# Two blocks of a transformer on one core: the last projection tile of the first mixer moved between the levels of the recurrence's inverse, and the modulation sums of the feed-forwards redistributed

## The chip, the core and the metric

The kernel runs on one core of one Trainium2 chip. The time is the device time of one execution in microseconds (us); lower is better. The engines named here are TensorE (PE, its weight loads PEld), VectorE (DVE), ScalarE (ACT), GpSimd (POOL) and SyncE (SP), which issues most DMAs. ACT issues DMAs too (ACTq): they stand in ACT's own queue, in order with its other instructions.

## The reference, cut to what matters

The input is 256 tokens of width 1024, float32. Two blocks of two layers follow each other.

In the first block a layer is: `z = rms_norm(h) @ w_in` (2840 columns), three mixers on parts of z, `h + mixed @ w_out`, then a feed-forward (layer 0: one SwiGLU of width 2816; layer 1: 8 experts of which each token uses 2), then a gated addition of `p` (called "ple"). The three mixers are a spatial gating, a recurrence with a decaying state (RWKV), and an attention with compressed blocks. The attention's columns of z are q (512), a pair of keys and values to be compressed (256), then k0, v0, k1, v1 (128 each) and 24 gates. In chunks of 64 tokens the recurrence needs the inverse of a unit triangular matrix for each head; the kernel builds it by doubling, in levels.

In the second block a layer is `mod = silu(c) @ ada_w[l] + ada_b[l]`, six vectors that shift, scale and gate, four mixers between modulated norms (one is a causal convolution over 31 tokens), and a SwiGLU feed-forward.

`mod` depends on `c` alone. The kernel computes it during the first block and the first layer of the second: `ada_w` is cut into 96 chunks of 128x1024 (512 KB each), 48 for each layer, and each is multiplied with the row silu(c) and summed by one VectorE instruction, "a sum".

## The kernel before, in words

The work of each engine is written out as one list by hand, in functions such as `pe_mixers1(l)`, `act_mixers1(l)`, `dve_mixers1(l)` and `sp_mixers1(l)`; nothing reorders it. An engine waits for named semaphores (`wait_ge`), and whatever stands behind the waiting instruction in its list waits too. The order of the program is: first mixer of layer 0 (`mix0`), feed-forward `ffn0`, `ple0`, `mix1`, the experts, `ple1`, then `mixb0`, `ffnb0`, `mixb1`, `ffnb1`.

**Projection.** `w_in` is read in eight tiles of 384 columns (`pe_win(s, t, i, ...)`, t the tile, i one of the two halves of the tokens; the last tile, 7, has 152 columns). Each half is 8 matmuls, each seen in the trace as two records, into PSUM bank 0 or 1, and ACT copies the bank to z with `z(t, i)`. The tiles' weights alternate between slots 0 and 1 of the ring. Tile 7 holds v1 and the gates before.

**The inverse.** For level n: `dve_rw_level` masks, `pe_rw_lx` multiplies (32 records of 64x64), ACT copies, `pe_rw_xlx` multiplies (64 records), `dve_rw_inverse` subtracts. Attention steps stand between them; `pe_at_turn_k` transposes the keys that `dve_at_rotate_k` has rotated, `pe_rw_solve` uses the finished inverse. `pe_at_values(l, u)` is the first use of v.

**Feed-forward.** After a first pair of blocks, ten pairs of 256 columns go through a product form with seven products instead of eight (`pe_ff_pair`), then eleven pairs of rows through the same form down (`pe_ff_down(s, p, n)`). For n=6 PE needs the sums of the hidden values and of the weights, four small and four large VectorE instructions (`dve_ff_hid_sums`, `dve_ff_down_sums`; "the down-sums of p"). The last three p are grouped by n: all n=1, all n=2, all n=6 and so on. Between them stand the modulation sums: `ADA_PAIRS` gives how many in each of the ten up pairs, and what is left is done one after each p of the down loop.

**Modulation chunks.** `ADA_PARTS` says how many chunks belong to which stretch. Each stretch has a few places in memory that take turns (`ADA_TURNS`; "wa" has two, "mix" three, "mixb" five). `act_ada_load(n)` first waits until the sum of the chunk that was in its place is done, then issues the DMA, on ACT's queue. In `dve_mixers1(1)` all "mix" sums stand before `dve_rw_mix(1, 0, 0)` and all "wa" sums before `dve_rw_wa(1)`, which adds the decay's base; PE's running sum of the decays (`pe_rw_cum`) follows from it through one sigmoid and one multiply. In `dve_mixers2(0)` the first nine "mixb" sums stand before `dve_cf_gate`, and PE turns the result in `pe_cf_turn`, between two halves of tile 2; then `act_cf_turn` copies and the convolution (`dve_cf_conv`) runs on VectorE.

`ada_mem`, 3072 columns, holds two of the places and, in its last third, the row silu(c).

Of the kernel before, what the change touches and what calls it, by code (L numbers as in the profile page):

```python
# [235 lines left out]
def build(nc, d):  # L236
# [60 lines left out]
    def slot(n):  # L297
        return ring[:, n, :]

    ROWS_SLOT, SMALL_SLOT = 2, 3  # L300
    WIN1 = [0, 1, 0, 1, 0, 1, 0, 1]
    KC_SLOT, VC_SLOT, WOUT1 = 0, 1, [0, 1, SMALL_SLOT]
# [19 lines left out]
    def turn(b, col, src):  # L322
        return pe(T.transpose, ps[:, b, col:col + P], src, C("ident"))
# [128 lines left out]


    def pe_win(s, t, i, where, width, parts=(0, 1)):

        pe.part("win")
        n = min(COLS, width - t * COLS)
        w = slot(where[t])[:, 0:KD * n].rearrange("p (k n) -> p k n", k=KD)
        b = (2 * t + i) % 2
        halves = (s, t) == ("mix0", 0)  # L460
        if 0 in parts:
            if i == 0 and not halves:
                pe.wait_ge(f"{s}.win{t}")
            if t:
                pe.wait_ge(f"{s}.z{t - 1}{i}")
        for part in parts:
            if i == 0 and halves:
                pe.wait_ge(f"{s}.win{t}.{part}")
            if (s[:4], t, i, part) == ("mixb", 0, 1, 0):
                pe.wait_ge(f"{s}.first{i}")  # L470
            elif t == 0:
                pe.wait_ge(f"{s}.xt{i}{part}")
            for k in range(4 * part, 4 * part + 4):
                if (s[:4], t, i, k) == ("mixb", 0, 1, 1):
                    pe.wait_ge(f"{s}.xt{i}0")
                mm(ps[:, b, 0:n], xt[:, k, i * P:(i + 1) * P], w[:, k, :], k == 0, k == KD - 1)
        if 1 in parts:
            pe.then_inc(f"{s}.proj{t}{i}")
# [230 lines left out]
    def act_at_gates(l):  # L709
        act.part("at")  # L710
        act.wait_ge(f"mix{l}.z71")
        act(S.activation, at_gt, z1[:, :, ZC + 1280:ZC + 1304], ACT.Sigmoid).then_inc(f"at.gates{l}")

# [18 lines left out]
    def dve_at_rotate_k(l):  # L732
        dve.part("at")
        dve.wait_ge(f"mix{l}.z61", "rope.ready0")
        for at in (ZC + 768, ZC + 1024):
            k_ = heads(z1[:, :, at:at + P], 2)
            dve_rotate(k_, k_, 2, 8, cos1, sin1, at_tmp)
        dve.then_inc(f"at.krotated{l}")
# [6 lines left out]
    def pe_at_turn_k(l):  # L745
        pe.part("at")
        pe.wait_ge(f"at.krotated{l}", f"at.rawT{l}1")
        for ty in range(2):
            for i in range(NT):
                turn(6, (2 * ty + i) * P, z1[:, i, ZC + 768 + 256 * ty:ZC + 896 + 256 * ty])  # L750
        pe.then_inc(f"at.k{l}")
# [19 lines left out]
    def pe_at_turn_pairs(l, i):  # L771
        pe.part("at")
        pe.wait_ge(f"at.pairs{l}", f"at.rotT{l}{i}")
        for a in range(4):
            turn(6 + i, a * P, at_dup[:, i, a].rearrange("p b d -> p (b d)"))
        pe.then_inc(f"at.turned{l}{i}")
# [218 lines left out]
    def pe_at_values(l, u):  # L995

        pe.part("at")
        ty, i, js, n = at_unit(u)
        pe.wait_ge(f"at.pt{l}{u}", f"mix{l}.z7{i}")
        vat = ZC + 896 + 256 * ty  # L1000
        w = len(js) * P
        for st in range(i + 1):
            for g in range(2):
                mm(ps[64 * g:64 * g + 64, i, js[0] * P:js[0] * P + w], z1[:, st, vat + g * HD:vat + (g + 1) * HD],
                   at_pt[:, u % 2, g, st * w:(st + 1) * w], (u, st) == (0, 0), (u, st) == (5, 1))
        pe.then_inc(f"at.values{l}{u}")
# [423 lines left out]
    def dve_rw_finish(l):  # L1430
# [23 lines left out]
                 "mixb": ("own0", "own1", "sums0", "sums1", "sums2")}  # L1454
    ADA_PAIRS = (3, 2, 3, 2, 3, 2, 3, 2, 3, 2)
    ADA_PARTS = ([(0, "ff", sum(ADA_PAIRS) + 8), (0, "mix", 11), (0, "wa", 4)],
                 [(1, "mixb", 14), (1, "ff", sum(ADA_PAIRS) + 9)])
    ada_spot, ada_before, ada_of = [], [], {}
# [1838 lines left out]
    def pe_mixers1(l):  # L3297
        s = f"mix{l}"

        def win(t, i, parts=(0, 1)):  # L3300
            pe_win(s, t, i, WIN1, DIN1, parts)
# [49 lines left out]
        win(6, 1, (1,))  # L3351
        win(7, 0)
        win(7, 1)
        pe_rw_lx(l, 1)
        pe_at_turn_k(l)
        pe_rw_xlx(l, 1)
        pe_at_turn_q(l, 0, "rot")
        pe_at_turn_q(l, 1, "rot")
        pe_rw_lx(l, 2)
        pe_at_turn_pairs(l, 0)  # L3360
        pe_rw_xlx(l, 2)
        pe_at_turn_pairs(l, 1)
        pe_rw_lx(l, 3)
        pe_at_scores(l, 0, f"at.x2{l}0", f"at.x2{l}1")
# [5 lines left out]
        pe_rw_xlx(l, 4)  # L3370
        pe_at_compressed(l)
        pe_rw_lx(l, 5)
        pe_rw_xlx(l, 5)
        pe_rw_hv(l)
        pe_rw_solve(l)
        pe_at_turn_w(l, 0, f"at.masked{l}1")
# [42 lines left out]
    def act_mixers1(l):  # L3419
        s = f"mix{l}"  # L3420

        def z(t, i):
            act_z(s, t, i, z1, DIN1, True)
        if l == 0:
            act.part("norm")
            act_root_table()
            for i in range(NT):
                act_norm(s, i, "x{i}")
        ada = iter([] if l == 0 else ada_of[0, "mix"])

        def load_ada(count):
            for n in itertools.islice(ada, count):
                act_ada_load(n)
        load_ada(3)
        z(0, 0)
# [10 lines left out]
        z(1, 1)  # L3446
        load_ada(2)
        z(2, 0)
# [27 lines left out]
        z(6, 1)  # L3476
        z(7, 0)
        act_at_q(l, 1, "raw")
        z(7, 1)
        act_rw_lx(l, 1)  # L3480
# [5 lines left out]
        act_at_pairs(l, 0)  # L3486
        act_at_pairs(l, 1)
        act_rw_lx(l, 3)
        act_at_cmp_pre(l)
# [5 lines left out]
        act_at_compressed(l)  # L3495
        act_rw_hv(l)
        act_at_exp(l, 1)
        act_at_pt(l, 0)
# [116 lines left out]
    def sp_mixers1(l, free):  # L3615
# [3 lines left out]
        def win(t):  # L3619
            n = KD * min(COLS, DIN1 - t * COLS)  # L3620
            sp.load(slot(WIN1[t])[:, 0:n], d["w_in"][l, t, :, 0:n], f"slot{WIN1[t]}", f"{s}.win{t}")
        for t in range(l == 0, 2):
            sp.wait_ge(*free[t])
            win(t)
        if l == 0:
# [8 lines left out]
                f"slot{SMALL_SLOT}", f"small{l}")  # L3634
        for t in range(2, TILES1):
            sp.wait_ge(f"{s}.proj{t - 2}1")
            win(t)
        for tag, where, t in (("kc", KC_SLOT, 6), ("vc", VC_SLOT, 7)):
            sp.wait_ge(f"{s}.proj{t}1")
            sp.load(slot(where)[:, 0:2048], d[f"{tag}_w1"][l], f"slot{where}", f"{tag}{l}")  # L3640
# [72 lines left out]
    def act_mixers2(l):  # L3713
# [23 lines left out]
        load_ada(2)  # L3737
        z(1, 0)
        z(1, 1)
        act_cf_gate(l)  # L3740
# [36 lines left out]
    def dve_mixers2(l):  # L3777
# [10 lines left out]
        if l == 0:  # L3788
            for n in ada_of[1, "mixb"][:9]:
                dve_ada_sum(n)  # L3790
# [27 lines left out]
        if l == 0:  # L3818
            for n in ada_of[1, "mixb"][9:]:
                dve_ada_sum(n)  # L3820
# [131 lines left out]
    def act_first():  # L3952
# [5 lines left out]
        act_norm("ple0", 0)  # L3958
        act_norm("ple0", 1, es=(1, 0))
        act.part("ple")  # L3960
        act_ple_table()
# [217 lines left out]
def lay_out(a):  # L4179
# [5 lines left out]
    gates = w_in[:, :, zc + 1280:].reshape(2, D, 2, 4, 3).transpose(0, 1, 4, 3, 2).reshape(2, D, 24)  # L4185
    w_in = np.concatenate([w_in[:, :, 512:zc], w_in[:, :, :512], q, w_in[:, :, zc + 512:zc + 1280], gates], axis=2)
    w_out = a["w_out"]
# [63 lines left out]
```

## Time and profile before

| | us |
|---|---|
| median of 3 runs | 2098.94 |
| lowest, highest | 2095.93, 2100.38 |
| the profiled execution's own time | 2097.74 |
| its span, first to last instruction | 2096.3 |
| mean granted clock of TensorE | 0.989 |

The span is what the trace covers; the execution's own time has 1.4 us more around it. All times of the trace are us from the span's start. A row of the timeline gives start, duration, engine, line (a helper's, the same for all), operation, what is written and read, shapes and how many instructions were merged into it; in brackets stands how long the engine was idle before it, and who ended that. The first mixer of layer 0 ends near 205, its inverse lies at 98 to 137; `ffn0` ends near 416, the first mixer of layer 1 runs from 455 to 655, `mixb0` from 1410 to 1540, `ffnb0` to 1750.

### The profile page before, as it was taken

What the parts mean: (1) busy time and instruction counts of PE and PEld (TensorE: products, weight loads), DVE (VectorE), ACT (ScalarE), POOL (GpSimd) and SP (SyncE); (2) the same over time, 40 slices, a digit from 0 to 9 for tenths busy, and PEclk for the clock granted to TensorE, in tenths of its full rate; (3) what the DMA queues carried; (4) which work ended last, traced back from release to release, by engine and by line L of the source; (5) the groups of instructions that cost most, each with busy time, mean ns of one, the idle gap of its engine ahead of it and who ended that gap; (6) DMA issues with size and microseconds to landing.
All of it is one profiled execution on the core that took longest, in us unless ns stands there. A gap on an engine that the chain in (4) does not pass through costs nothing.

```text
span 2096.3 us, 31499 instructions
## 1 busy us (share of the span) xinstructions
PE 2018.8 (96%) x13197; PEld 1200.8 (57%) x13197; DVE 976.0 (47%) x1755; ACT 414.8 (20%) x917; POOL 60.7 (3%) x63
## 2 busy tenths in 40 slices
PE   8988999999988999999999999999999999999997
PEld 5674997465754433322333233265679944669973
DVE  2664898735663100000000000046769984847676
ACT  2454100032453000100101001042420002331001
POOL 0021000000110000000000000100000000000000
PEclk9999999999999999999999999999999999999999
DMA  6231977246224999999999999946377734445430
GB/s 240 77 129 80 366 280 279 106 176 232 80 106 159 400 425 412 416 424 411 424 412 424 424 424 423 384 152 251 118 290 280 280 127 154 140 171 221 162 141 30
DMA packets 70613, 536.02 MB, mean 256 GB/s; under 512 B 10112, under 2 KB 10624, under 8 KB 28384
## 3 DMA queue, kind: packets, MB, share of 16 engines
q1 hardware_dynamic: 53824, 474.28, 56.5%
q10 hardware_dynamic: 13968, 50.86, 6.4%
q0 software_dynamic: 2672, 8.78, 1.2%
q8 instruction: 107, 1.75, 0.3%
q14 instruction: 42, 0.34, 0.0%
HBM read 528.25 MB, written 7.75 MB: 256 GB/s over the span
## 4 chain that ended last, share of the span: by engine, by line
PE 68%; DVE 21%; DMA 6%; ACT 3%; issue 2%; DVEq 0%; ACTq 0%; SPq 0%
PE ps L91 68%; DVE ring L91 14%; DMA ring<-in_moe 6%; DVE transposed L91 2%; ACT ring L91 2%; DVE ada_chunks L91 1%; DVE stat L91 1%; DVE natural L91 1%; DVE z L91 1%; DVE gates L91 0%; ACT L91 0%; ACT natural L91 0%; ACT z L91 0%; DVE residual L91 0%; DVEq L75 0%
## 5 line engine op out<-in xcount | busy, mean ns | idle before, releaser
L91 PE MATMUL ps<-ring 128*32 128x512 f32 (+8 forms) x5968 | 879.5, 444 | 33.8 <-DVE ring L91 15.3
L91 PEld LDWEIGHTS ps<-ring 128*128 128x128 f32 (+4 forms) x5968 | 469.9, 152 | 377.3 <-issue 337.3
L91 PE MATMUL ps<-ring,transposed 128*128 128x384 f32 (+4 forms) x1408 | 470.6, 490 | 3.3 <-ACT transposed L91 2.0
L91 PEld LDWEIGHTS ps<-ring,transposed 128*128 128x128 f32 x1408 | 260.1, 191 | 185.8 <-issue 63.4
L91 PE MATMUL ps<-ring,z 128*32 128x512 f32 (+4 forms) x1718 | 327.7, 581 | 0.3 <-ACT z L91 0.3
L91 DVE TENSOR_TENSOR z<-z,ps 128x256 f32<-128x256 f32 (+4 forms) x80 | 34.6, 433 | 623.3 <-ACT z L91 602.1
L91 DVE TENSOR_TENSOR ring<-ring 128x512 f32<-128x512 f32 (+3 forms) x320 | 275.9, 862 | 17.3 <-ACT ring L91 0.8
L91 PEld LDWEIGHTS ps<-ring,z 128*32 128x32 f32 (+3 forms) x1718 | 110.7, 129 | 195.3 <-issue 192.6
L91 PE MATMUL ps<-natural,ring 128*128 128x128 f32 (+1 forms) x1472 | 174.6, 275 | 1.4 <-DVE natural L91 1.4
L91 PEld LDWEIGHTS ps<-natural,ring 128*128 128x128 f32 x1472 | 169.6, 192 | 2.1 <-DVE natural L91 1.9
L91 ACT COPY z<-ps 128x256 f32<-128x256 f32 (+6 forms) x112 | 46.9, 419 | 504.5 <-PE ps L91 498.3
L91 DVE TENSOR_TENSOR transposed<-transposed,ps 128x512 f32<-128x512 f32 (+1 forms) x120 | 74.5, 621 | 44.8 <-PE ps L91 36.1
L91 ACT ACTIVATE z<-transposed 128x512 f32<-128x512 f32 x30 | 18.9, 630 | 333.7 <-DVE transposed L91 333.7
L91 ACT ACT_TABLE_LOAD x59 | 75.7, 1283 | 14.8 <-issue 11.3
L91 ACT ACTIVATE z<-ps 128x256 f32<-128x256 f32 (+2 forms) x67 | 25.0, 373 | 215.6 <-PE ps L91 210.1
L91 DVE SCALAR_TENSOR_TENSOR ring<-ring,ada_chunks 128x1024 f32<-128x1024 f32 x51 | 62.5, 1225 | 8.2 <-DMA ring<-in_ada 2.7
L91 DVE SCALAR_TENSOR_TENSOR ring<-ring 128x256 f32<-128x256 f32 (+2 forms) x126 | 59.4, 472 | 4.5
L91 DVE SCALAR_TENSOR_TENSOR ada_chunks<-ada_chunks 128x1024 f32<-128x1024 f32 x42 | 51.5, 1225 | 16.4 <-DMA ada_chunks<-in_ada 12.7
L91 ACT COPY transposed<-ps 128x256 f32<-128x256 f32 (+1 forms) x55 | 23.3, 424 | 179.6 <-PE ps L91 176.4
L91 ACT COPY ring<-ps 128x512 f32<-128x512 f32 (+4 forms) x80 | 41.5, 518 | 82.2 <-PE ps L91 76.5
L91 PEld LDWEIGHTS ps<-constants,z 128*128 128x128 f32 (+1 forms) x263 | 26.8, 146 | 49.8 <-issue 46.4
L91 ACT ACTIVATE natural<-residual 128x512 f32<-128x512 f32 (+2 forms) x52 | 31.0, 597 | 105.7 <-DVE residual L91 98.5
(165 smaller groups left out, 1096.8 us busy)
## 6 DMA issues: line engine op xcount, KB each, us to landing
ring<-in_moe SPq DMA_DIRECT2D x87, 2048.0 KB, 20.2
ring<-in_moe SPq DMA_DIRECT2D x90, 1024.0 KB, 18.8
ring<-in_ffn_up SPq DMA_DIRECT2D x66, 1024.0 KB, 7.0
ring<-in_w_in SPq DMA_DIRECT2D x25, 1536.0 KB, 7.3
ring<-in_ffn_down SPq DMA_DIRECT2D x33, 1024.0 KB, 6.9
ring<-in_ada ACTq DMA_DIRECT2D x51, 512.0 KB, 6.0
ada_chunks<-in_ada ACTq DMA_DIRECT2D x42, 512.0 KB, 5.9
ring<-in_w_out SPq DMA_DIRECT2D x12, 1536.0 KB, 7.6
```

Source lines behind the costliest of these rows:

```text
L91: self.ins = None if self.book.counting else op(*args, **kw)
```

## The change

Four parts.

1. The columns of `w_in` are ordered k0, k1, gates, v0, v1 instead of k0, v0, k1, v1, gates. Tile 7 then holds the last columns of v0 and all of v1, and only `pe_at_values` needs it.
2. Tile 7's weights go to `ada_mem` instead of slot 1; in layer 1 their load waits for the last "wa" sum. The compression weights "vc" are loaded ahead of "kc", behind tile 5.
3. On PE, `win(7, 0)` and `win(7, 1)`, which stood together ahead of the first level, become four parts of 4 matmuls: half 1 before levels 2 and 3, half 0 before level 5 and before the solve. ACT's copies move with them.
4. The modulation: the last up pair takes 3 sums instead of 2; the down loop of `ffn0` has 5 sums left instead of 8, that of `ffnb0` 6 instead of 9. "mix" has 12 chunks instead of 11, "wa" 5 instead of 4, "mixb" 16 instead of 14, of which 11 instead of 9 are summed before `dve_cf_gate`. Two "mix" chunks are asked for in `ple0`, and three instead of two before `z(2, 0)`.

```diff
-    WIN1 = [0, 1, 0, 1, 0, 1, 0, 1]
+    WIN1 = [0, 1, 0, 1, 0, 1, 0, None]
...
+    def win_tile(where, t):
+        return ada_mem if where[t] is None else slot(where[t])
...
     def act_at_gates(l):
         act.part("at")
-        act.wait_ge(f"mix{l}.z71")
-        act(S.activation, at_gt, z1[:, :, ZC + 1280:ZC + 1304], ACT.Sigmoid).then_inc(f"at.gates{l}")
+        act.wait_ge(f"mix{l}.z61")
+        act(S.activation, at_gt, z1[:, :, ZC + 1024:ZC + 1048], ACT.Sigmoid).then_inc(f"at.gates{l}")
...
-    ADA_PAIRS = (3, 2, 3, 2, 3, 2, 3, 2, 3, 2)
-    ADA_PARTS = ([(0, "ff", sum(ADA_PAIRS) + 8), (0, "mix", 11), (0, "wa", 4)],
-                 [(1, "mixb", 14), (1, "ff", sum(ADA_PAIRS) + 9)])
+    ADA_PAIRS = (3, 2, 3, 2, 3, 2, 3, 2, 3, 3)
+    ADA_PARTS = ([(0, "ff", sum(ADA_PAIRS) + 5), (0, "mix", 12), (0, "wa", 5)],
+                 [(1, "mixb", 16), (1, "ff", sum(ADA_PAIRS) + 6)])
...
         win(6, 1, (1,))
-        win(7, 0)
-        win(7, 1)
         pe_rw_lx(l, 1)
         pe_at_turn_k(l)
         pe_rw_xlx(l, 1)
         pe_at_turn_q(l, 0, "rot")
         pe_at_turn_q(l, 1, "rot")
+        win(7, 1, (0,))
         pe_rw_lx(l, 2)
         pe_at_turn_pairs(l, 0)
         pe_rw_xlx(l, 2)
         pe_at_turn_pairs(l, 1)
+        win(7, 1, (1,))
         pe_rw_lx(l, 3)
...
         pe_at_compressed(l)
+        win(7, 0, (0,))
         pe_rw_lx(l, 5)
         pe_rw_xlx(l, 5)
         pe_rw_hv(l)
+        win(7, 0, (1,))
         pe_rw_solve(l)
...
-        ada = iter([] if l == 0 else ada_of[0, "mix"])
+        ada = iter([] if l == 0 else ada_of[0, "mix"][2:])
...
-        load_ada(3)
+        load_ada(1)
         z(0, 0)
         load_ada(2)
         z(0, 1)
...
         z(1, 1)
-        load_ada(2)
+        load_ada(3)
         z(2, 0)
...
-        z(7, 0)
         act_at_q(l, 1, "raw")
-        z(7, 1)
...
         act_at_pairs(l, 1)
+        z(7, 1)
         act_rw_lx(l, 3)
...
         act_rw_hv(l)
+        z(7, 0)
         act_at_exp(l, 1)
...
-        for t in range(2, TILES1):
+        for t in range(2, TILES1 - 1):
             sp.wait_ge(f"{s}.proj{t - 2}1")
             win(t)
-        for tag, where, t in (("kc", KC_SLOT, 6), ("vc", VC_SLOT, 7)):
+        if l == 1:
+            sp.wait_ge(f"ada.sum{ada_of[0, 'wa'][-1]}")
+        win(TILES1 - 1)
+        for tag, where, t in (("vc", VC_SLOT, 5), ("kc", KC_SLOT, 6)):
...
         z(1, 0)
+        load_ada(2)
         z(1, 1)
         act_cf_gate(l)
...
-            for n in ada_of[1, "mixb"][:9]:
+            for n in ada_of[1, "mixb"][:11]:
                 dve_ada_sum(n)
         dve_cf_gate(l)
...
+        for n in ada_of[0, "mix"][:2]:
+            act_ada_load(n)
+        act.part("ple")
         act_ple_table()
         act_ple(0, 0)
...
-    w_in = np.concatenate([w_in[:, :, 512:zc], w_in[:, :, :512], q, w_in[:, :, zc + 512:zc + 1280], gates], axis=2)
+    pairs, k0, v0, k1, v1 = (w_in[:, :, zc + at:zc + at + n] for at, n in ((512, 256), (768, P), (896, P), (1024, P), (1152, P)))
+    w_in = np.concatenate([w_in[:, :, 512:zc], w_in[:, :, :512], q, pairs, k0, k1, gates, v0, v1], axis=2)
```

The other lines follow from these: the places of k and v in z, and which of the two halves waits for the tile's load.

## Rows read from the trace of the kernel before

**Rows 1.** The page's busy times: us, share of the span, instructions.
```profile
PE 2018.8 (96%) x13197; PEld 1200.8 (57%) x13197; DVE 976.0 (47%) x1755; ACT 414.8 (20%) x917; POOL 60.7 (3%) x63
```

**Rows 2.** Timeline of PE, inverse of layer 0.
```profile
99.73 6.98 PE L91 MATMUL ps<-ring,transposed 128*128 128x384 f32 x40
106.64 1.15 PE L91 MATMUL ps<-gates 64*64 64x64 f32 x32
107.72 0.66 PE L91 MATMUL ps<-constants,z 128*128 128x128 f32 x4
...
112.64 1.15 PE L91 MATMUL ps<-gates 64*64 64x64 f32 x32 [1.22 <-DVE gates L91]
...
136.42 0.76 PE L91 MATMUL ps<-z,gates 64*64 64x128 f32 x10 [1.55 <-ACT z L91]
```

**Rows 3.** Groups by form, PE, 99 to 107 us: busy, mean ns, idle before.
```profile
L91 PE MATMUL ps<-ring,transposed 128*128 128x152 f32 x32 | 4.3, 293 | 0.0
```

**Rows 4.** Timeline of DVE, layer 0: rotation of q first, rotation of k last.
```profile
99.68 1.27 DVE L91 TENSOR_TENSOR ring<-z,rope 128x128 f32<-128x128 f32 x4
...
106.69 0.42 DVE L91 TENSOR_TENSOR z<-ring 128x32 f32<-128x32 f32 x2
```

**Rows 5.** Timeline of PE, down part of `ffn0` and of `ffnb0`.
```profile
355.20 3.60 PE L91 MATMUL ps<-ring 128*128 128x512 f32 x8
...
405.16 10.52 PE L91 MATMUL ps<-ring 128*128 128x512 f32 x20 [2.58 <-DVE ring L91]
...
1688.74 3.60 PE L91 MATMUL ps<-ring 128*128 128x512 f32 x8
...
1739.06 1.52 PE L91 MATMUL ps<-ring 128*128 128x512 f32 x3 [2.95 <-DVE ring L91]
```

**Rows 6.** Timeline of DVE in the same stretches.
```profile
352.01 2.87 DVE L91 TENSOR_TENSOR ring<-ring 128x512 f32<-128x512 f32 x4
...
395.08 1.23 DVE L91 SCALAR_TENSOR_TENSOR ring<-ring,ada_chunks 128x1024 f32<-128x1024 f32 x1
...
402.14 2.87 DVE L91 TENSOR_TENSOR ring<-ring 128x512 f32<-128x512 f32 x4
...
1684.94 2.87 DVE L91 TENSOR_TENSOR ring<-ring 128x512 f32<-128x512 f32 x4
...
1736.05 2.87 DVE L91 TENSOR_TENSOR ring<-ring 128x512 f32<-128x512 f32 x4
```

**Rows 7.** Windows: us, busy of PE, PEld, DVE, ACT, POOL; granted clock, DMA share, GB/s.
```profile
406.23:409.64 3.41, 3.41 (x6) 1.33 (x5) 1.01 (x2) 1.02 (x3) 0.00 (x0) 0.50 1.02 429
...
1737.40:1740.80 3.40, 1.74 (x4) 0.87 (x5) 2.56 (x9) 0.00 (x0) 0.00 (x0) 1.00 0.98 366
```

**Rows 8.** Timeline of DVE, layer 1: ninth "mix" sum, third "wa" sum, the decay's base.
```profile
486.01 1.23 DVE L91 SCALAR_TENSOR_TENSOR z<-z,ada_chunks 128x1024 f32<-128x1024 f32 x1 [4.82 <-DMA z<-in_ada]
...
510.93 1.23 DVE L91 SCALAR_TENSOR_TENSOR ada_chunks<-ada_chunks 128x1024 f32<-128x1024 f32 x1 [5.42 <-DMA ada_chunks<-in_ada]
...
513.60 1.49 DVE L91 TENSOR_TENSOR ring<-ps,ring 128x512 f32<-128x512 f32 x2
```

**Rows 9.** DMA issues at 464.1, 467.2 and 505.9 us: KB, us to landing.
```profile
ada_chunks<-in_ada ACTq DMA_DIRECT2D x1, 512.0 KB, 3.2
...
z<-in_ada ACTq DMA_DIRECT2D x1, 512.0 KB, 10.1
...
ada_chunks<-in_ada ACTq DMA_DIRECT2D x1, 512.0 KB, 5.0
```

**Rows 10.** Timeline of PE, layer 1, the running sum of the decays.
```profile
516.69 1.13 PE L91 MATMUL ps<-ring,constants 128*128 128x256 f32 x4
```

**Rows 11.** Timeline of PE and of ACT, `mixb0`, from the convolution's turn.
```profile
1442.48 0.65 PE L91 MATMUL ps<-constants,ring 128*128 128x128 f32 x4 [0.50 <-DVE ring L91]
...
1490.88 0.65 PE L91 MATMUL ps<-constants,ring 128*128 128x128 f32 x4 [1.47 <-DVE ring L91]
...
1445.22 0.59 ACT L91 COPY ring<-ps 128x512 f32<-128x512 f32 x1 [2.73 <-issue]
```

More of the change, by code:

```diff
@@ L457, in pe_win @@
         n = min(COLS, width - t * COLS)
-        w = slot(where[t])[:, 0:KD * n].rearrange("p (k n) -> p k n", k=KD)
+        w = win_tile(where, t)[:, 0:KD * n].rearrange("p (k n) -> p k n", k=KD)
         b = (2 * t + i) % 2
@@ L461, in pe_win @@
         if 0 in parts:
-            if i == 0 and not halves:
+            if i == (s[:4] != "mixb" and t == TILES1 - 1) and not halves:
                 pe.wait_ge(f"{s}.win{t}")
@@ L734, in dve_at_rotate_k @@
         dve.wait_ge(f"mix{l}.z61", "rope.ready0")
-        for at in (ZC + 768, ZC + 1024):
+        for at in (ZC + 768, ZC + 896):
             k_ = heads(z1[:, :, at:at + P], 2)
@@ L749, in pe_at_turn_k @@
             for i in range(NT):
-                turn(6, (2 * ty + i) * P, z1[:, i, ZC + 768 + 256 * ty:ZC + 896 + 256 * ty])
+                turn(6, (2 * ty + i) * P, z1[:, i, ZC + 768 + P * ty:ZC + 896 + P * ty])
         pe.then_inc(f"at.k{l}")
@@ L999, in pe_at_values @@
         pe.wait_ge(f"at.pt{l}{u}", f"mix{l}.z7{i}")
-        vat = ZC + 896 + 256 * ty
+        vat = ZC + 1048 + P * ty
         w = len(js) * P
@@ L3620, in win @@
             n = KD * min(COLS, DIN1 - t * COLS)
-            sp.load(slot(WIN1[t])[:, 0:n], d["w_in"][l, t, :, 0:n], f"slot{WIN1[t]}", f"{s}.win{t}")
+            sp.load(win_tile(WIN1, t)[:, 0:n], d["w_in"][l, t, :, 0:n], "last_win" if WIN1[t] is None else f"slot{WIN1[t]}", f"{s}.win{t}")
         for t in range(l == 0, 2):
@@ L3818, in dve_mixers2 @@
         if l == 0:
-            for n in ada_of[1, "mixb"][9:]:
+            for n in ada_of[1, "mixb"][11:]:
                 dve_ada_sum(n)
```

## The prediction

> **What bounds the kernel now.** I read the page first. TensorE is busy for 96% of the span [rows 1], so an edit can gain only where TensorE stands idle, and idle time that nobody ends sooner gains nothing. What PE idles is the rest, 77 us, and most of it lies outside this change. The timeline of PE, with what ended each gap, gives the places: in each first mixer some gaps between the levels of the inverse, of which the first and the last are 1.22 and 1.55 us [rows 2]; and one gap near the end of each of two feed-forwards, 2.58 and 2.95 us, ended by VectorE [rows 5]. Against these I laid the timelines of DVE and ACT and the issues of the ACT queue, since the change moves modulation chunks ("sums") from two feed-forwards into three stretches of mixers.
>
> **Tile 7 in four parts.** The work of PE stays the same: 32 records of 128x152, 4.3 us [rows 3], and they end where the first level's product starts, at 106.64 [rows 2], so they began at about 102.3. Taken out, that product (1.15 us) can begin at 102.3 and ends at 103.4. The next instruction in PE's order is the turn of the keys, and it waits for the rotated keys. VectorE works without a real pause from 99.68 to 107.11 at the rotation of q, the pairs, the clearing and the rotation of k [rows 4]; nothing in that chain needed tile 7 (k moves within tile 6, same shapes). So the turn moves only from 107.72 to about 107.17, 0.55 us, and PE now idles 3.8 us from 103.4. The parts, about 1.05 us each, then go into four gaps before level 2, level 3, level 5 and the solve; two gaps are just filled to the end (about 0.1 us over). ACT copies part i=0 before the exponentials of unit 1, which takes 0.4 us of a gain that would be 0.45. I take **-0.35 us a layer, -0.7 in all**. The bounds: nothing, or the whole 4.3 us a layer if the DVE chain were not last. The gates now wait for tile 6, and the second compression weights load earlier; both were done long before they are used, so nothing. The load of tile 7 into the chunk memory is hidden in layer 0 (it starts earlier than before); in layer 1 it waits for the last sum of "wa", which ends some 35 us before the tile's use now.
>
> **The tails of the feed-forwards.** One sum costs DVE 1.34 us (two of them fill 510.93 to 513.60 [rows 8]; one stands at 395.08 in the tail [rows 6]). In the first feed-forward the last down-sums end at 402.14+2.87=405.01 and PE starts 0.15 later [rows 5, 6]. The change drops three sums of the tail and puts one more into pair 10, net 2.7 us earlier: 402.3. But the extra one sits ahead of the down-sums of p=1, which end at 354.88 while PE wants them at 355.20 [rows 5, 6]: they come at 356.2, and PE stalls 1.16 us there. PE then reaches the place of the old gap 1.16 us later than it did (402.4, now 403.6), with the sums ready. Gain 405.16-403.57=1.6. In the other feed-forward the slack is larger: sums at 1687.81+1.34 plus 0.14, PE wants 1688.74, stall 0.55; the gap was up to 1739.06, PE would now start at 1736.5, gain 2.6. **Together -4.2 us** (bounds -5.5 if the stalls at p=1 don't come, -2.8 if another 1.3 us of sums is late). The loads of the projections that wait for the last sum get earlier; PE did not wait for them.
>
> **The clock after a gap.** In the window 406.23 to 409.64, right behind the 2.58 us gap, the granted clock is 0.50, so PE lost 1.7 us; behind the 2.95 us gap it is 1.00 [rows 7]. So such a gap brings the half clock (1.2 GHz) some times and not others. With the first gap away I count **-1.7 us**. The Trainium skill ("TensorE: Matmul & The Clock Gate", "Why this matters for your kernels") says that gaps between bursts of matmuls drop the rate; here that speaks against the change, because it makes three longer gaps than it removes; taken as a law it would also have slowed the stretch after 1739, and the trace does not show that. The three new gaps are 3.8 us in each of two mixers and some 4 in the third (below). A stretch at half clock costs at most the same 1.7; in the inverse part of it falls on waiting. I take 0.9, 0.9 and 1.6: **+3.4 us** (bounds 0 and 5.1).
>
> **Chunks in layer 1's first mixer.** The sums of "wa" stand ahead of the step that adds the decays (513.60), for which PE waits at once: its running sum starts at 516.69, behind one multiply [rows 8, 10]. Two places in memory take turns, so the load of the new fifth chunk waits for the sum of the third, on ACT's queue, ahead of the copies of tile 4 and of the lora input. Before, DVE had waited 5.42 us for the third chunk, to 510.93 [rows 8]. Now: third sum 1.3, a DMA, fifth sum 1.34, instead of two sums, 2.67. A DMA of a chunk takes 3.2 us alone and 5.0 at this very place [rows 9]; at this hour the queue is quiet, so I take 3.4 and get +3.4. The new twelfth "mix" chunk adds to it: its load waits for the sum that starts at 486.01 [rows 8], and the copy of tile 2 stands behind it on ACT, about 0.7 us late for PE by my estimate; the chunk should land before 495, and the delay of the mixing steps is then taken up by DVE's waits. **+4.1 us** (bounds +3.2 and +5.7; with a chunk that takes 10.1 us as one did beside a weight load [rows 9], +3.5 more).
>
> **Chunks in the second block's first mixer.** Eleven sums instead of nine stand ahead of the gate of the convolution. PE had already waited 0.50 us there for DVE, to 1442.48 [rows 11], and its turn stands between two projections, so it comes at least 2x1.34=2.7 us later, and some 4 if the eleventh chunk is late. Some is given back: the convolution began only when ACT had copied at 1445.22, 2.73 us held by its own DMA issues, and PE had 1.47 us of waiting at 1490.88 and 0.4 just before [rows 11]. Between 2.7-1.9=0.8 and, with a chunk that comes another 2.4 us late, 5.1-1.9=3.2 I take **+2.2 us**.
>
> **Sum**: -0.7 -4.2 -1.7 +3.4 +4.1 +2.2 = +3.1 us. The profiled execution took 2097.74 (span 2096.3 and 1.4 around it), 1.2 below the median 2098.94. 2097.74+3.1+1.2 gives **2102.0 us**. This measurement tells 0.2%, 4.2 us: below 2094.7 is faster, above 2103.1 slower.
>
> **Rivals.**
> *The forecast*, gain at the tails, given back to the two queues of chunks: 0.50, of which 0.12 lie above 2103.1.
> *A late chunk*: the twelfth chunk takes 10.1 us beside the weight load, the fifth 5.0, or the other block pays its upper bound of 3.2: 2102.0 plus 3.5, or 1.6, or 1.0, or all of them: 2103 to 2108, slower. For it: DVE already waited for DMAs at 486.01 and 510.93 [rows 8]. Against: the fifth meets an empty queue. 0.25.
> *No half clock from the new gaps*: 2102.0-3.4=2098.6, no change. For it the 1.00 behind 2.95 us, against it that these gaps are longer. 0.12, with 0.04 of it below 2094.7.
> *The other sign: no wait for the fifth chunk.* If the chunks are in place when DVE reaches them, or DVE's own slack takes the sums, the 4.1 and the 2.2 fall away, and with them the third gap's 1.6 of half clock: 2102.0-7.9=2094.1. It decides at DVE's start of the decay step: it must stay at 513.6 or so. Against it, the load can't be issued before the third sum. 0.08.
> *The tile's parts save all they move*: 4.3 us a layer instead of 0.35, and no 3.8 us gap: 2102.0-7.9-1.8=2092.3, faster. It needs the keys rotated by 103.5, and they were at 107.1 [rows 4]. 0.05.
>
> Faster 0.15 (0.04+0.08 and most of the last), slower 0.37 (0.25+0.12), no change the rest, 0.48. The range takes in the late chunk and the quiet clock with the low bounds: 2095.5 to 2108.
>
> **What would show it.** In the trace after: a gap of PE of some 3.8 us ahead of the turn of the keys, ended by DVE, in both layers, and none before level 2; no gap of 2.6 to 3 us in the grouped part of the two feed-forwards, but one of about 1.2 and 0.5 at p=1; in layer 1, DVE waiting for DMA twice among five "wa" sums, and PE idle some 2.5 us ahead of the lora products and 1 ahead of the running sum; in the second block a PE gap of 3 to 5 us at the convolution's turn. I am wrong if the five sums take no second round trip, or if the rotated keys come earlier than 7 us behind the first inverse.

## The result, and the profile after

The changed kernel takes 2103.22 us (median of 16 runs, 2100.98 to 2106.42), the kernel before, on the same chip, 2097.98 us (16 runs, 2094.08 to 2102.04). The ratio is 1.0023, 95% interval 1.0014 to 1.0032: slower, by 4.8 us by the ratio, just past the 0.2% that tell it from no change. The forecast was 2102.0. The profiled execution took 2101.63 us with a span of 2100.2, 3.9 more than the span before.

The page's busy times of the changed kernel, beside [rows 1]:

```profile
PE 2024.5 (96%) x13197; PEld 1206.6 (57%) x13197; DVE 975.7 (46%) x1755; ACT 414.4 (20%) x917; POOL 60.1 (3%) x63
```

The instructions are as many as before, yet PE is busy 5.7 us longer. The same matmuls ran slower: the change lengthened stretches at the lower clock.

The timeline of PE, inverse of layer 0, the lines that answer to [rows 2]:

```profile
102.04 1.15 PE L91 MATMUL ps<-gates 64*64 64x64 f32 x32
106.69 1.11 PE L91 MATMUL ps<-constants,z 128*128 128x128 f32 x4 [3.50 <-DVE z L91]
107.73 3.68 PE L91 MATMUL ps<-gates 64*64 64x64 f32 x64
111.34 1.50 PE L91 MATMUL ps<-constants,z 128*128 128x128 f32 x8
112.67 1.20 PE L91 MATMUL ps<-ada_chunks,transposed 128*128 128x152 f32 x8
113.80 1.15 PE L91 MATMUL ps<-gates 64*64 64x64 f32 x32
```

A gap of 3.50 us ahead of the turn of the keys, ended by VectorE; then four keys in 1.11 us, not 0.66, and 64 products in 3.68 us, in a place where they took 2.08 before. The gap of 1.22 us ahead of level 2 is filled by the tile's part. The timeline of DVE there, beside [rows 4]: the rotation of the queries, the pairs, four clearings and a fifth, then the rotation of the keys. No pause in it is longer than 0.17 us.

```profile
99.21 1.27 DVE L91 TENSOR_TENSOR ring<-z,rope 128x128 f32<-128x128 f32 x4
...
101.24 0.89 DVE L91 COPY ring<-z 128x512 f32<-128x512 f32 x2
102.25 0.92 DVE L91 MEMSET ring<- 128x64 f32 x4
103.34 0.48 DVE L91 MEMSET ring<- 128x512 f32 x1 [0.17 <-DVE ring L91]
103.96 0.87 DVE L91 TENSOR_TENSOR ring<-z,rope 128x32 f32<-128x32 f32 x4
...
106.22 0.42 DVE L91 TENSOR_TENSOR z<-ring 128x32 f32<-128x32 f32 x2
```

Windows of the changed kernel; the granted clock is the third number from the end. The first lies in the inverse of layer 0, the second is the window of [rows 7], the third holds layer 1's "wa" sums, the fourth its inverse, the last the convolution's turn in `mixb0`:

```profile
104.00:112.00 8.00, 5.31 (x71) 4.87 (x72) 4.17 (x15) 2.45 (x4) 4.13 (x5) 0.59 0.29 119
406.23:409.64 3.41, 3.41 (x9) 1.52 (x8) 0.69 (x1) 0.00 (x0) 0.00 (x0) 1.00 0.00 0
510.00:517.00 7.00, 5.62 (x12) 2.98 (x13) 3.69 (x7) 2.29 (x4) 0.00 (x0) 0.76 0.23 75
553.00:560.00 7.00, 6.30 (x78) 5.85 (x79) 3.43 (x7) 2.60 (x4) 5.04 (x5) 0.55 0.07 25
1445.00:1455.00 10.00, 7.18 (x16) 4.37 (x17) 7.09 (x15) 0.59 (x1) 0.00 (x0) 0.57 0.61 244
```

The half clock (0.50, 1.2 GHz) left the first feed-forward's tail and came to four other places; the window of layer 1's "wa" sums is one that the forecast did not have. In the kernel before, all but the second of these windows stood at 1.00.

The timeline of PE in the two feed-forwards, beside [rows 5]: a short gap at p=1, and the groups of 24 with nothing ahead of them.

```profile
356.90 3.67 PE L91 MATMUL ps<-ring 128*128 128x512 f32 x8 [0.87 <-DVE ring L91]
...
1695.73 3.67 PE L91 MATMUL ps<-ring 128*128 128x512 f32 x8 [0.74 <-DVE ring L91]
...
1741.30 10.46 PE L91 MATMUL ps<-ring 128*128 128x512 f32 x24
```

Layer 1, the timeline of DVE from the third "wa" sum, beside [rows 8], and the timeline of PE, beside [rows 10]:

```profile
508.37 1.23 DVE L91 SCALAR_TENSOR_TENSOR ada_chunks<-ada_chunks 128x1024 f32<-128x1024 f32 x1 [5.35 <-DMA ada_chunks<-in_ada]
...
512.92 1.23 DVE L91 SCALAR_TENSOR_TENSOR ada_chunks<-ada_chunks 128x1024 f32<-128x1024 f32 x1 [1.98 <-DMA ada_chunks<-in_ada]
...
514.26 1.49 DVE L91 TENSOR_TENSOR ring<-ps,ring 128x512 f32<-128x512 f32 x2
```

```profile
511.38 4.54 PE L91 MATMUL ps<-ring 128*128 128x512 f32 x8 [2.46 <-ACT ring L91]
...
518.34 1.03 PE L91 MATMUL ps<-ring,constants 128*128 128x256 f32 x4
```

The fifth sum makes the second round trip: its DMA took 3.3 us, for which the forecast had 3.4. PE's wait of 2.46 us ahead of the products of the lora input is followed by the half clock: eight of them take 4.54 us, where they took 2.74 before.

`mixb0`, the timelines of PE and of DVE, beside [rows 11]:

```profile
1447.82 1.12 PE L91 MATMUL ps<-constants,ring 128*128 128x128 f32 x4 [6.85 <-DVE ring L91]
1448.72 23.25 PE L91 MATMUL ps<-ring,transposed 128*128 128x384 f32 x64
...
1496.97 0.66 PE L91 MATMUL ps<-constants,ring 128*128 128x128 f32 x4
```

```profile
1443.52 1.23 DVE L91 SCALAR_TENSOR_TENSOR ring<-ring,ada_chunks 128x1024 f32<-128x1024 f32 x1 [2.63 <-DMA ring<-in_ada]
...
1445.73 1.23 DVE L91 SCALAR_TENSOR_TENSOR ada_chunks<-ada_chunks 128x1024 f32<-128x1024 f32 x1 [0.98 <-DMA ada_chunks<-in_ada]
```

Both new chunks came late. From the issues of DMA, the tenth and the eleventh chunk (us to landing is last):

```profile
ring<-in_ada ACTq DMA_DIRECT2D x1, 512.0 KB, 9.3
...
ada_chunks<-in_ada ACTq DMA_DIRECT2D x1, 512.0 KB, 8.8
```

**Where the 3.9 us are.** I split the span at rows of PE that every kernel here has: the first transform of the inverse in layer 0, the transform behind the solve, the turn behind the first feed-forward, the running sum, the same transform in layer 1, the first group of 62 in `mixb0`, the turn at [rows 11]'s 1490.88, the close of the last feed-forward. Each stage is a difference of two starts, in us, of one execution:

| stage | before | after | difference | forecast |
|---|---|---|---|---|
| inverse and solve, layer 0 | 40.62 | 42.62 | +2.00 | +0.55 |
| to the turn behind `ffn0` | 277.20 | 272.93 | -4.27 | -3.3 |
| to the running sum, layer 1 | 101.18 | 105.57 | +4.39 | +4.1 |
| to behind the solve, layer 1 | 69.90 | 68.54 | -1.36 | +0.55 |
| to the 62 of `mixb0` | 835.13 | 833.83 | -1.30 | 0 |
| `mixb0` to 1490.88's turn | 69.16 | 76.26 | +7.10 | +3.8 |
| to the close of `ffnb0` | 258.56 | 256.34 | -2.22 | -2.6 |

The two ends add -0.44. The forecast's column adds to 3.1, the trace to 3.9. A stage that an edit hardly touches moves too: the one to the 62 of `mixb0` took from 833.83 to 836.50 us in the twelve traces of this document, so its -1.30 is no finding.

### The profile page after: what moved, and what is told of

The parts are those of the page before. It is cut to its first block, busy times and chain, and to the rows that moved or that the text cites. A ratio compares the mean times of both kernels' runs of the same rounds, so it can differ in the third digit from the quotient of the medians.

```text
span 2100.2 us, 31499 instructions
## 1 busy us (share of the span) xinstructions
PE 2024.5 (96%) x13197; PEld 1206.6 (57%) x13197; DVE 975.7 (46%) x1755; ACT 414.4 (20%) x917; POOL 60.1 (3%) x63
## 4 chain that ended last, share of the span: by engine, by line
PE 73%; DVE 15%; DMA 6%; ACT 3%; issue 2%; DVEq 0%; SPq 0%; ACTq 0%
PE ps L91 73%; DVE ring L91 9%; DMA ring<-in_moe 5%; DVE transposed L91 2%; ACT ring L91 2%; DMA ada_chunks<-in_ada 1%; DVE ada_chunks L91 1%; DVE stat L91 1%; DVE natural L91 1%; DVE z L91 1%; ACT natural L91 0%; ACT L91 0%; ACT z L91 0%; DVE residual L91 0%; DVE gates L91 0%
## 5 line engine op out<-in xcount | busy, mean ns | idle before, releaser
L91 PE MATMUL ps<-ring,transposed 128*128 128x384 f32 (+3 forms) x1344 | 463.7, 501 | 3.3 <-ACT transposed L91 2.0
L91 PEld LDWEIGHTS ps<-ring,transposed 128*128 128x128 f32 x1344 | 252.6, 191 | 185.8 <-issue 65.0
L91 PE MATMUL ps<-constants,z 128*128 128x128 f32 (+1 forms) x263 | 44.2, 295 | 7.3 <-DVE z L91 7.0
```

The source lines that it names most:

```text
L91: self.ins = None if self.book.counting else op(*args, **kw)
```

## The experiments

Each kernel was timed in five rounds; those of one group ran on one chip beside the kernel before. The changed kernel was in none of the groups. Where a median is set against its 2103.22 us, the two come from different sessions; the ratios to the kernel before are the safer comparison (1.0023, 1.0014 to 1.0032, for the change).

### First group: which part costs what

Before: 2097.93 us (33 runs).

**e1_tile_only**: the tile's four parts without the moved chunks. Against the changed kernel:

```diff
-    ADA_PAIRS = (3, 2, 3, 2, 3, 2, 3, 2, 3, 3)
-    ADA_PARTS = ([(0, "ff", sum(ADA_PAIRS) + 5), (0, "mix", 12), (0, "wa", 5)],
-                 [(1, "mixb", 16), (1, "ff", sum(ADA_PAIRS) + 6)])
+    ADA_PAIRS = (3, 2, 3, 2, 3, 2, 3, 2, 3, 2)
+    ADA_PARTS = ([(0, "ff", sum(ADA_PAIRS) + 8), (0, "mix", 11), (0, "wa", 4)],
+                 [(1, "mixb", 14), (1, "ff", sum(ADA_PAIRS) + 9)])
...
```

The places of the loads, and the nine sums ahead of the convolution's gate, go back with them.

> Parts 1 to 3 of the change alone (tile 7 late and in four parts), all modulation chunks as before. My theory (the rotated keys set the pace, so the parts save only about 0.4 us a layer, and the new 3.5 us gap brings the half clock): 0 to +3.5 us against before, and a PE gap of 3.4 to 3.8 us ahead of the turn of the keys in both layers, ended by VectorE. Rival (the tile's parts save all 4.3 us a layer, and the loss comes from the chunks alone): -8 us. Second rival (a neutral move, the clock stays full): -0.7 us.

**e2_chunks_only**: the reverse, the kernel before with these three lines and the places of the loads as changed.

> Part 4 of the change alone (the modulation chunks), tile 7 as before. My theory (tails of the two feed-forwards gain 4.2 us and up to 1.7 of half clock, the fifth wa chunk costs 4.1, the two more mixb chunks cost about 7 with the half clock behind their gap): +2 to +6 us against before, the gap at the convolution's turn 5 to 7 us long. Rival (the loss of the change comes from the tile's parts): -4 to -6 us. The two parts are far apart in the program, so with the tile alone the differences should add up to that of the whole change, about +4.8.

Measured: tile alone 2099.44 us (12 runs), ratio 1.0013 (1.0 to 1.0026); chunks alone 2101.13 us (12 runs), 1.0015 (1.0007 to 1.0024). By the ratios the tile costs 2.7 us and the chunks 3.1, by the medians 1.5 and 3.2; the ratios add to 5.9, and the whole change measured 4.8, within the intervals. The gaps ahead of the keys in the first are 3.49 and 3.46 us, as expected; the gap at the convolution's turn in the second is 7.82 us, longer than the 5 to 7 expected. In the traces the stage of layer 0's inverse is 43.51 us with the tile alone and 40.62 with the chunks alone, 40.62 before: its cost is wholly the tile's. `mixb0`'s stage is 69.18 with the tile alone and 76.71 with the chunks alone, so that cost is wholly the chunks'.

**e3_mixb_as_before** and **e4_four_wa**: the change with one group of chunks put back.

```diff
-                 [(1, "mixb", 16), (1, "ff", sum(ADA_PAIRS) + 6)])
+                 [(1, "mixb", 14), (1, "ff", sum(ADA_PAIRS) + 8)])
...
```

The later load and the sums ahead of the gate go back too.

> The whole change, but mixb has 14 chunks with 9 sums ahead of the gate, as before, and the tail of ffnb0 keeps 8 sums instead of 6. My theory: the 6.85 us gap at the convolution's turn shrinks to 0.5 and the half clock behind it goes, 7 us less at the end of that mixer; two sums more in the tail of ffnb0 (2.7 us) bring back 2.5 us of its gap. Net 4 to 5 us faster than the change, so about the time of before, -1 to +1.5 us. Rival (the gap is slack that the convolution on VectorE would have cost anyway): the change's own +4.8, or +7 with the tail's loss.

```diff
-    ADA_PARTS = ([(0, "ff", sum(ADA_PAIRS) + 5), (0, "mix", 12), (0, "wa", 5)],
+    ADA_PARTS = ([(0, "ff", sum(ADA_PAIRS) + 6), (0, "mix", 12), (0, "wa", 4)],
```

> The whole change, but wa has 4 chunks, as before, and the tail of ffn0 6 sums instead of 5. My theory: the second wait for a DMA among the wa sums goes, PE's 2.46 us gap ahead of the lora products with it, 4 us less at the running sum of the decays; the tail of ffn0 has its last down-sums 1.3 us later, at about the time that PE wants them, so nothing is lost there. 3.5 to 4 us faster than the change, +0.5 to +1.5 us against before. Rival (the decays are not on the path, PE's work behind them has slack): +4.8, as the change.

Measured: `mixb` put back 2101.26 us (10 runs), ratio 1.0013 (1.0 to 1.0026); four "wa" sums 2098.98 us (12 runs), 1.0008 (0.9997 to 1.0019). Without the fifth sum the stage to the running sum is 101.54 us, where the change has 105.57 and the kernel before 101.18: it cost 4.0 us in these two traces, and the twelfth "mix" chunk nothing that matters. (Over all traces the stage is 101.18 to 103.17 us with four "wa" sums and 105.22 to 106.13 with five.) And a tail of 6 sums in `ffn0` closed the gap of 2.58 us as fully as one of 5. With `mixb` put back, `mixb0`'s stage is 69.54 and the last feed-forward's 258.51, 6.7 back and 2.2 lost: -4.5 by the trace, but -2.0 by the medians, with intervals that overlap. The expectation, -1 to +1.5 us against before, was missed: it is 2.7 by the ratio, and the gap at the turn shrank to 1.40 us, not 0.5. The place is certain, its size in a mean execution is not.

### Second group: what the tile's move costs, and a remedy

Before: 2098.12 us (35 runs).

**e5_clear_later**: VectorE clears behind the rotation of the keys.

```diff
         dve.then_inc(f"at.pairs{l}")
+
+    def dve_at_clear(l):
+        dve.part("at")
         dve(V.memset, at_blk.rearrange("p v n g b -> p (v n g) b")[:, :, 15:16], 0.0)
...
         dve_at_rotate_k(l)
+        dve_at_clear(l)
```

> The changed kernel with one edit: VectorE's five clearings of the attention's buffers (1.6 us with their gap, at 102.25 to 103.82 of layer 0) come behind the rotation of the keys, not ahead of it. Theory: once the tile is gone from its place, VectorE's chain (rotate the queries, copy the pairs, clear, rotate the keys) is what TensorE's turn of the keys waits for, so the turn starts up to 1.1 us earlier (the keys' projection is copied out at 102.7, the rotation started at 103.96): about 8.4 us behind the first inverse's matmuls, not 9.5, in both layers, and the gap falls from 3.5 to about 2.4 us; 1 to 4 us less than the changed kernel, depending on whether the half clock stays away: 2099 to 2102. Rival: the gap is there because of what TensorE itself has left out, and something else (the copy of the queries, ScalarE's order) holds the turn: the turn stays at 9.5 us and the time at 2103.

**e6_tile_in_gap**: the tile's second token half in one piece in the gap.

```diff
         pe_rw_lx(l, 1)
+        win(7, 1)
         pe_at_turn_k(l)
...
-        win(7, 1, (0,))
         pe_rw_lx(l, 2)
         pe_at_turn_pairs(l, 0)
         pe_rw_xlx(l, 2)
         pe_at_turn_pairs(l, 1)
-        win(7, 1, (1,))
```

> The changed kernel with the tile's second token half (two parts, 2.4 us) in one piece ahead of the turn of the keys, in TensorE's gap of 3.5 us, and not in two pieces behind it. Theory: the gap and the half clock behind it are what the tile's move cost; the half fills 2.4 us of the gap, the inverse's first products run in 2.1 us again where the change took 3.7, and the places that it leaves lie in the recurrence's chain, so they close up in part: 1.5 to 3 us a layer, 3 to 6 in all, 2097 to 2100. Rival: the levels wait on VectorE and ScalarE in any case, so that TensorE's work may stand anywhere: no more than 1 us off 2103.

Measured: clearing later 2100.20 us (12 runs), ratio 1.0 (0.9989 to 1.001), 3.0 less than the change by the medians and 4.8 by the ratios; the half in the gap 2098.30 us (12 runs), 0.9997 (0.9989 to 1.0006), 4.9 less by the medians and 5.5 by the ratios, and level with the kernel before, though it still holds the costly chunks. Neither interval meets the change's. The timelines of PE, first with the clearing later, then with the half in the gap:

```profile
105.46 1.11 PE L91 MATMUL ps<-constants,z 128*128 128x128 f32 x4 [2.30 <-DVE z L91]
106.51 3.11 PE L91 MATMUL ps<-gates 64*64 64x64 f32 x64
```

```profile
103.26 2.33 PE L91 MATMUL ps<-ada_chunks,transposed 128*128 128x152 f32 x16
106.83 0.66 PE L91 MATMUL ps<-constants,z 128*128 128x128 f32 x4 [1.24 <-DVE z L91]
107.41 2.08 PE L91 MATMUL ps<-gates 64*64 64x64 f32 x64
...
111.01 1.15 PE L91 MATMUL ps<-gates 64*64 64x64 f32 x32 [0.49 <-DVE gates L91]
```

With the clearing later the gap is 1.2 us shorter, as VectorE's chain says; the half clock came all the same but ended sooner. With the gap filled the turn comes no earlier (9.47 us behind the first transform; 9.47 in the change), and all that is won is won behind it: the products take 2.08 us again. Layer 1 shows the same, a gap of 1.20 us and 2.08 us. Layer 0's inverse takes 40.22 and 39.42 us, against 42.62 in the change and 40.62 before.

**e7_tile_gap_few_chunks**: both edits, with 12, 4 and 14 sums and tails of 6 and 8. **e8_chunks_where_hidden**: the kernel before with these counts, and the loads in `ple0` and of `mix1` placed for twelve "mix" chunks.

```diff
-    ADA_PARTS = ([(0, "ff", sum(ADA_PAIRS) + 5), (0, "mix", 12), (0, "wa", 5)],
-                 [(1, "mixb", 16), (1, "ff", sum(ADA_PAIRS) + 6)])
+    ADA_PARTS = ([(0, "ff", sum(ADA_PAIRS) + 6), (0, "mix", 12), (0, "wa", 4)],
+                 [(1, "mixb", 14), (1, "ff", sum(ADA_PAIRS) + 8)])
```

> The two edits above together, with the modulation sums where they were found hidden: 12 in layer 1's mixer, 4 (not 5) at its second place, 14 (not 16) in the second mixer of layer 0, 26 and 6 in the first feed-forward, 26 and 8 in the later one. Theory: the terms add: the fifth sum gives back 3 to 4 us, the two in the second mixer 7 with 2 to 3 lost again at the last feed-forward's tail, the tile 3 to 5: 2092 to 2096, faster than both kernels. Rival: the inverse's gaps move the rest about, and what one place gains the next loses: 2098, as before.

> The kernel before, its tile where it was, with the same counts of modulation sums as the run above (12, 4, 14; 26 and 6, 26 and 8). Theory: only the first feed-forward's tail changes: its gap of 2.58 us and the half clock behind it go, 4 us, and 0.4 comes back in layer 1: about 2094.5, 3.5 under before. Rival: the extra sum in the last pair and the twelfth in layer 1 eat it: 2097 to 2098.

Measured: 2096.97 us (12 runs), ratio 0.9991 (0.9981 to 1.0001), and 2096.21 us (12 runs), 0.9988 (0.9976 to 0.9999). Both missed what I expected of them. (The trace of e8 has a half clock at two places behind waits of 1.47 and 2.33 us, and its execution, 2099.34 us, was 3.1 above the median.) With both edits the turn comes at 8.28 us, early enough, but the clearings now stand in front of VectorE's work on the next products (timeline of PE):

```profile
106.46 0.66 PE L91 MATMUL ps<-constants,z 128*128 128x128 f32 x4
107.05 2.08 PE L91 MATMUL ps<-gates 64*64 64x64 f32 x64
...
112.27 1.15 PE L91 MATMUL ps<-gates 64*64 64x64 f32 x32 [2.12 <-DVE gates L91]
```

and the stage is 40.77 us, 1.35 more than with the half in the gap alone. Of that, 0.44 us is level 2's first product, which starts 14.09 us behind the first transform, not 13.65, and 0.66 a pause in the solve that shows no releaser. What the turn had gained was waited for two steps later.

### Third group: the two open points

Before: 2098.25 us (23 runs).

**e9_gap_few_no_clear**: the run with everything, without the later clearing.

> The tile's half in the gap and the few modulation sums (12, 4, 14; 26 and 6, 26 and 8) as in the run that joined everything, but VectorE's clearings where the change has them. In that run the turn of the keys came early and the inverse's next products then waited 2.12 us for VectorE, which had the clearings in front of them; with the half in the gap alone the same wait was 0.49 us. Theory: the two edits take the same gap and do not add, the clearings are better left ahead: layer 0 from its first transform to the end of the solve in 39.4 us, not 40.8; layer 1 likewise 1 to 2 us shorter; 2093 to 2096 in all. Rival: the wait of 2.12 us is hidden by the 1.24 us that the turn gains, no difference from the joined run: 2097.

**e10_fifteen_mixb**: the change with one new sum in `mixb0`, not two.

```diff
-                 [(1, "mixb", 16), (1, "ff", sum(ADA_PAIRS) + 6)])
+                 [(1, "mixb", 15), (1, "ff", sum(ADA_PAIRS) + 7)])
```

> The changed kernel with 15 sums in layer 0's second mixer, not 16, and 26 and 7 in the last feed-forward, not 26 and 6; the tenth chunk's load still stands ahead of the second tile's second copy, the eleventh's is gone. Theory: each of the two late chunks costs its own landing, so that the convolution's turn, 6.85 us late on the change and 1.4 us with 14 sums, comes some 2.7 to 4 us late; 0 to 1.3 us comes back at the last feed-forward's tail: 2100 to 2102. Rival: one cause for the whole, the first load behind the ninth, whose landing of some 7 us starts late whatever follows: 5 to 6 us late still, 2103.

Measured: e9 2092.40 us (12 runs), ratio 0.9978 (0.9965 to 0.9991): 4.6 us faster than the kernel before by the ratio and the lowest median here. Its interval overlaps those of e7 and e8, which ran on another chip, so that it beats them is not shown. Its wait ahead of the next products is 0.49 us again, not 2.12; the stage is 40.47 us, with a pause of 0.80 us in the solve that shows no releaser. Against e7 the traces show 0.3 us less in layer 0's inverse and 1.1 less in layer 1's (40.54, not 41.66, from its first transform), not the 4.6 us between the medians. e10 took 2101.82 us (12 runs), ratio 1.0015 (1.0003 to 1.0027). The convolution's turn of e10, and its gap at the end of the last feed-forward (PE):

```profile
1446.34 0.66 PE L91 MATMUL ps<-constants,ring 128*128 128x128 f32 x4 [3.51 <-DVE ring L91]
...
1740.54 8.82 PE L91 MATMUL ps<-ring 128*128 128x512 f32 x20 [0.97 <-DVE ring L91]
```

From the group of 62 to that turn are 23.77 us with 15 sums and 27.11 with 16. With 14 they are 21.66 in e3, which differs from e10 only here and in one sum of the last tail, and 20.76 to 21.98 in all six kernels that have 14; with 16, 27.11 to 28.09 in five. So the first new sum costs 2 to 3 us and the second 3.3 or more, not 1.34 each. The rival, one cause for the whole, is out. The gap of 3.51 us has no half clock behind it: the granted clock is 1.00 over 1446 to 1456 us.

## Why the prediction came out right

The total was right to 1.2 us, and its largest terms by their mechanism. Part of that closeness is luck. The difference was forecast as +3.1 us and measured as 4.8 by the ratio (5.2 by the medians), and the kernel before came out 0.96 us lower than the median that the forecast started from. In the trace, two terms were short, by 1.45 us in layer 0 and 3.3 in `mixb0`, and most of this is offset by stages that no term foresaw: layer 1's, 1.9 us under its forecast, the long stage, -1.3, and `ffn0`'s, 1.0 under. The likeliest kind of result was given as no change (0.48, against 0.37 for slower); 2103.22 lies 0.1 us past the line that was drawn for slower.

Of the signs that were named, the gaps ahead of the keys (3.50 and 3.47 us for 3.8), those at p=1 (0.87 and 0.74 for 1.2 and 0.5), the two waits among five "wa" sums and the idle time ahead of the lora products (2.46 for 2.5) came. Two did not: PE has no gap ahead of the running sum, where 1 us was said, and the gap at the convolution's turn is 6.85 us, not 3 to 5.

- **The turn of the keys** moved from 10.03 us behind the first transform to 9.47, 0.56 earlier where 0.55 was said: VectorE's chain sets it. e5 shortened the chain and the turn followed to 8.27.
- **The half clock in the inverse** is the first mis-sized term. It was charged 0.9 us a layer; in layer 0 the turn and the products up to the end of the second turn took 3.69 us before ([rows 2]'s 107.72 to 111.41) and 6.15 in the change, 2.46 more. I had reckoned that part of it falls on waiting, and little did: level 2's first product starts 16.58 us behind the first transform, not 14.95, though the keys' turn came earlier. So the tile's parts, forecast as -0.35 us and +0.9 for the clock, cost 2.0 us in layer 0 (1.6 to 2.9 in the five traces that have them as the change has). The bound "at most the same 1.7" for one stretch at half clock was wrong. e6, which fills the gap with the same tile, brought the clock back to 1.00 and the stage below the kernel before.
- **Layer 1's inverse** seems to go the other way, by -1.36, but the stage holds two things. From the running sum to the inverse's first transform it took 28.60 us before and 25.92 in the change, -2.68: the kernel before had a half clock there (granted 0.66 over 535 to 540 us), which e1, e4 and e8 did not have with as many "wa" sums (26.90 us), so 1.7 of it is chance; and PE's wait for VectorE at 534.06, 1.13 us, fell to 0.25. From the first transform to behind the solve it took 41.30 us before and 42.62 in the change, +1.32, where 0.55 was said. What this costs is the clock and not the gap, as the same code shows in two traces. First the change's layer 1 (PE), then e10's:

```profile
553.70 1.11 PE L91 MATMUL ps<-constants,z 128*128 128x128 f32 x4 [3.47 <-DVE z L91]
554.75 3.68 PE L91 MATMUL ps<-gates 64*64 64x64 f32 x64
```

```profile
555.46 0.66 PE L91 MATMUL ps<-constants,z 128*128 128x128 f32 x4 [3.46 <-DVE z L91]
556.04 2.08 PE L91 MATMUL ps<-gates 64*64 64x64 f32 x64
```

  The gaps are equal, the clock fell in one and not in the other. Where it stayed at 1.00, in e10 and e4, layer 1's inverse took 40.20 and 40.10 us, less than with the tile in its old place (40.93 to 41.30 in three traces). Where it fell at once, in the change and e3, it took 42.62 and 44.08.
- **The tails**: -3.3 (with the clock's return) and -2.6 forecast. In the first one, from the start of its down part, I read -3.4, in the second -2.2. The stalls at p=1 came, and the clock at 406 to 409 was back at 1.00.
- **The fifth "wa" sum**: +4.1 forecast, +4.4 measured with the twelfth "mix", 4.0 of it given back by e4. The round trip is right to the tenth: measured from the turn behind `ffn0`, VectorE's decay step comes 3.40 us later. The other 1.0 us is not the late copy of tile 2 that the forecast had for its 0.7. The lora products at half clock, 1.8 us longer, keep PE busy past the time when the decays are ready. That the two sizes are alike is luck.
- **`mixb0`** is the second mis-sized term: +2.2 for the chunks and 1.6 for the clock, +7.1 measured. What is given back was sized well: 2.2 us, for which the forecast had 1.9. The step that failed is the price of the chunks, "2.7, and some 4 if the eleventh is late": the turn came 6.35 us later (27.11 behind the group of 62, not 20.76), because both landed late. Their DMAs took 9.3 and 8.8 us beside the load of a projection's tile (1536 KB, 9.1 us). And the clock took 2.9 us, not 1.6: the turn's 1.12 against 0.65, the 64 matmuls' 23.25 against 20.81 in e10.

Of the rivals, the late chunk is what happened in `mixb0` (where it allowed 1.0 us more for it; without the clock the term came to 4.2, 2.0 more than the 2.2), and its result, slower, is the one that was measured. That the new gaps bring no half clock is refuted for this trace, where all three did, and the wait ahead of the lora products too; other traces show that it was no certainty. The Trainium skill ("TensorE: Matmul & The Clock Gate", "Why this matters for your kernels") warns of gaps between bursts of matmuls, and for the three new gaps of the change it held. As a law the traces do not bear it out: the gaps of 3.51 us in e10's `mixb0` and of 3.46 us in layer 1 of e4 and e10 had no half clock behind them, nor had that of 2.95 us of [rows 7].

**Open.** Undoing both chunks of `mixb0` (e3) or one (e10) gives back 4.5 and 4.3 us at that place and the last feed-forward by the traces, but 2.0 and 1.4 us by the medians, with intervals wide enough for either. A likely reason, not shown, is that a trace is one draw of where the half clock falls. The 2.9 us of the clock at the turn are in the change's trace and not in e10's, though the gap there is 3.51 us. And the wait of 1.46 us before 1486.15 in e9's trace was followed by a window at 0.63, and the stage to the close of `ffnb0` took 263.34 us against 258.56; the wait of 1.47 us at the same place in the kernel before [rows 11] was not. Those 4.8 us are most of what e9's profiled execution, 2097.79 us, has above its own median of 2092.40. They also hide in the trace what e9 gains over e7 by the medians; where that gain lies stays open.

## What to carry to other kernels

Before moving filler work out from under a chain of another engine, read how long that chain still runs: the matmuls that are taken away leave a gap that lasts until the chain ends. Here the gap alone cost nothing (40.1 us with it, 41 without, in layer 1), and the half clock behind it, which came in most traces, cost 2 us or more. Fill such a gap with just as much work as it has room for. Two edits that use the same gap did not add here (layer 0's inverse: 39.42 us with one, 40.77 with both). And a load whose place in memory comes free only with an earlier sum costs a round trip on the path, not the engine's 1.3 us: count the DMA beside what else is being loaded (3.3 us alone, 9 beside a weight load).

## What the runs showed of the hardware

A gap of 2.30 us ahead of the keys in e5 was followed by the half clock (granted 0.79 over 104 to 112 us), a gap of 3.50 us in the change by a longer stretch of it (0.59), and the gap of 1.24 us in e6 by none (1.00). But 1.46 us were followed by it in e9, and 2.95 us in [rows 7] and 3.46 and 3.51 us in e10 were not. The same wait of 2.33 us in the tail of `ffnb0` was followed by it in e8 (20 matmuls in 10.52 us) and not in e7 (8.82 us). So the length of the gap alone does not decide. A row of e9, with the clock third from the end:

```profile
1486.00:1500.00 14.00, 13.85 (x59) 10.80 (x60) 9.13 (x19) 4.35 (x6) 0.00 (x0) 0.63 0.00 1
```

In the kernel before, the same window, which holds its own wait of 1.47 us, has PE busy for 12.53 us with 95 instructions at 1.00. DMAs of one size, 512 KB on one queue, took from 3.2 to 10.1 us to land ([rows 9]); the long ones named here had a weight load beside them.
